# Rotary embedding as one dense tile, and a third buffer of queries and keys, in a hybrid attention layer

## The edit

- Queries and keys are copied from PSUM in f32 to a staging tile (ScalarE), and from there in bf16 to their place (GpSimd), not turned.
- The 16 rotary rows of both heads, all 2048 tokens, go to DRAM and come back as two tiles of 128x512 (the rows, and the rows with their halves exchanged). GpSimd multiplies one by the sine table, VectorE the other by the cosine table and adds them, and the bf16 result goes by DMA over the unturned rows. Each step comes a set number of dense chunks after the one before.
- The permutation matmuls, and the full-size tables, are gone.
- A third pair of query and key buffers: window w computes those of window w + 2. The first two windows' are computed in the stage that normalises x.
- The gates of A are computed in windows 0 to 3 and 8 to 10 straight into za; what is left at the end of a half is a reciprocal and two GpSimd multiplications per 512 columns. For the last pair these lie in B's first group.
- Window 10 holds the memory keys and values and most of B's values, window 11 the rest and B's first queries and keys. The pieces of the bias table start in window 11 (the load of the first included, which stood before window 0), then two in B's first group and three in each of the next three.

```diff
-        add("GA%d" % hf, w_in[:, OFF_GA + 256 * hf:OFF_GA + 256 * hf + 256], 8)
+                if g == 1 and s == 2:
+                    add("GA%d" % hf, w_in[:, OFF_GA + 256 * hf:OFF_GA + 256 * hf + 256], 8)
...
-        ropeC = multi[:, 0:4096].bitcast(F32)
-        ropeS = multi[:, 4096:8192].bitcast(F32)
+        stg = [multi[:, 4096 * i:4096 * i + 4096].bitcast(F32) for i in range(2)]
+        qTs.append(multi[:, 4096:6144])
+        kTs.append(multi[:, 6144:8192])
+        SLOT = [(0, 2, 1)[w % 3] for w in range(12)]
...
+        rots = [multi[:, 11264:11776], rp[:, 0:256].bitcast(BF16)]
...
+        def qk_chunks(w, which, si=0, lags=(5, 9, 2)):
...
+                def c1(tb=tb, bx=bx):
...
+                    mm_group(b, lambda c: wv[:, c, jj * 128:jj * 128 + 128], lambda c: hT[:, c, sl], 4, 8, [wk])
+                    sch.op("act", lambda e: e.activation(out=st[:, sl], in_=banks[b][:, :], func=AF.Copy),
+                           reads=[bkey(b)], writes=[("st", si, tb)])
+                    sch.op("pool", lambda e: e.tensor_copy(out=dst[:, sl], in_=st[:, sl]),
+                           reads=[("st", si, tb)], writes=[(dn, slot, tb)])
+                    if tb == 3:
+                        if jj == 1:
+                            wq.release(idx[wname])
+                        put()
+                        later(lags[0], take)
+                out_ += [c0, c1]
+
+            def put():
+                prs = []
+                for d0, r0, r1 in ((0, 0, 16), (16, 0, 8)):
+                    for h in range(2):
+                        prs.append((scr[h, d0:d0 + r1 - r0, :, :],
+                                    st[64 * h + r0:64 * h + r1, :].rearrange("p (tb n) -> p tb n", tb=4)))
+                sch.dmas("sp", prs, reads=[("st", si, tb) for tb in range(4)], writes=[("scrR", which)],
+                         semkey="rw%d" % which)
+
+            def take():
+                for u in (1, 0):
+                    sch.dma("sp", out=TU[:, u, :], in_=scrR[which][:, 8 * u:8 * u + 16, :], reads=[("scrR", which)],
+                            writes=[("TU", which, u)], semkey="rr%d%d" % (which, u))
+                later(lags[1], turn)
+
+            def turn():
+                for (e_, u, tab, tk) in (("pool", 1, ropeS, "ropeS"), ("dve", 0, ropeC[:, :], "ropeC")):
+                    sch.op(e_, lambda e: e.tensor_tensor(out=TU[:, u, :], in0=TU[:, u, :], in1=tab, op=ALU.mult),
+                           reads=[tk, ("TU", which, u)], writes=[("TU", which, u)])
+                later(lags[2], give)
+
+            def give():
+                sch.op("dve", lambda e: e.tensor_tensor(out=rot, in0=TU[:, 0, :], in1=TU[:, 1, :], op=ALU.add),
+                       reads=[("TU", which, 0), ("TU", which, 1)], writes=[("rot", which)])
+                for tb in range(4):
+                    sch.dmas("sp", [(dst[64 * h:64 * h + 16, tbsl(tb)], rot[32 * tb + 16 * h:32 * tb + 16 * h + 16, :])
+                                    for h in range(2)], reads=[("rot", which)], writes=[(dn, slot, tb)],
+                             semkey="ro%d%d" % (which, tb))
+            return out_
...
-            def late():
...
-                sch.op("pe", lambda pe: pe.matmul(banks[by][:, :], lhsT=perm[:, :], rhs=qbs[iq], start=True,
-                                                  stop=True), reads=[("qb", iq), "perm"], writes=[bkey(by)])
-                sch.op("dve", lambda e: e.tensor_tensor(out=t2[:, :], in0=banks[by][:, :], in1=ropeS[:, sl],
-                                                        op=ALU.mult), reads=[bkey(by), ("ropeS", 0), ("ropeS", 1)], writes=[("t2", i2)])
-                sch.op("pool", lambda e: e.tensor_tensor(out=dst[:, sl], in0=t1[:, :], in1=t2[:, :], op=ALU.add),
-                       reads=[("t1", i1), ("t2", i2)], writes=[(dn, slot, tb)])
...
+        fill = v0[6] + v0[7]
+        also(fill, 0, alias2)
+        for w_ in range(2):
+            fill += qk_chunks(1, w_)
+        todo += [(15, f_) for f_ in fill]
...
-        ebr_load()
+        mem_ch = [km_chunk(0), vm_chunk(0), km_chunk(1), vm_chunk(1)] + [f_ for kp in range(8) for f_ in vB_chunks(0, kp)]
+        gl = [[f_ for jj in range(2) for tb in range(4) for f_ in ga_chunks(hf, jj, tb)] for hf in range(2)]
+        ga = [gl[0][0:4], gl[0][4:8], gl[0][8:12], gl[0][12:16], [], [], [], [], gl[1][0:6], gl[1][6:12], gl[1][12:16], []]
+        qk0B = [qkB_chunk(0, w_, tb) for w_ in range(2) for tb in range(4)]
         for w in range(12):
             hf, g, jj = subs[w]
-            dense = []
-            if w < 11:
-                dense = interleave(qk_jobs(w + 1), v_list(w), 3)
...
+            if w < 10:
+                v_ = v_list(w)
+                dense = qk_chunks(w + 2, 0) + spread(v_[:4], ga[w][:len(ga[w]) // 2])
+                dense += qk_chunks(w + 2, 1) + spread(v_[4:], ga[w][len(ga[w]) // 2:])
...
+            elif w == 10:
+                dense = mem_ch[:4] + spread(mem_ch[4:16], ga[w])
             else:
-                for i in range(2):
-                    dense += [km_chunk(i), vm_chunk(i)]
-                for kp in range(8):
-                    dense += vB_chunks(0, kp)
+                sch.inherit("rp", ("rot", 1))
+                ebr_load()
+                dense = mem_ch[16:] + qk0B
                 for n in range(5):
-                    dense.insert(4 * n + 3, ebr_half)
+                    dense.insert(3 * n + 1, ebr_half)
...
-        drain_pv(0)
-        pre = [qkB_chunk(0, w_, tb) for tb in range(4) for w_ in range(2)]
-        for n_ in range(4):
-            pre.insert(3 * n_ + 1, ebr_half)
-        for f_ in fin_list(1, 1, pre, 0):
-            f_()
...
             if gi < 4:
-                for k_ in range(2):
-                    dense.insert(3 * k_ + 2, ebr_half)
+                for k_ in range(3 if gi else 2):
+                    dense.insert(2 * k_ + 1, ebr_half)
+            if gi == 0:
+                fin_in(1, 1, dense, (len(dense) + 6) // len(items) + 1, 1, 3, 0)
```

More of the change, by code:

```diff
@@ L105, in dma, with dmas @@
         self.eng[e].dma_start(out=out, in_=in_).then_inc(d[0], 16)
+        tok = ("d_" + semkey, d[0], d[1], "dma_" + semkey)
+        self.commit(tok, reads, writes)
+        return tok
+    def dmas(self, e, pairs, reads=(), writes=(), semkey=None):
+        self.deps(e, reads, writes)
+        if semkey not in self.dsem:
+            self.dsem[semkey] = [self.nc.semaphore("d_" + semkey).__enter__(), 0]
+        d = self.dsem[semkey]
+        for out, in_ in pairs:
+            d[1] += 16
+            self.eng[e].dma_start(out=out, in_=in_).then_inc(d[0], 16)
         tok = ("d_" + semkey, d[0], d[1], "dma_" + semkey)
@@ L428, in build @@
         scrB = [nc.dram_tensor("scrB%d" % i, [2, 512], F32).ap() for i in range(3)]
+        scrR = [nc.dram_tensor("scrR%d" % i, [8, 24, 512], F32).ap() for i in range(2)]
         def wkeys(k):
@@ L446, in rc_join, with later, chunk @@
                         reads=[("scr", sem)], writes=[skey + (h,)] + ([skey] if h else []), semkey=sem + "2%d" % h)
+        due = []
+        nch_ = [0]
+        def later(n, f_):
+            due.append((nch_[0] + n, len(due), f_))
+            due.sort(key=lambda a: a[:2])
+        def chunk(f_):
+            f_()
+            nch_[0] += 1
+            while due and due[0][0] <= nch_[0]:
+                due.pop(0)[2]()
         def v_half(wname, slot, kp, u, tok0, stp, last):
@@ L477, in vB_chunks, with tbsl, c0 @@
             return [v_half("B%dv" % hf, hf, kp, u, 128 * (2 * kp + u), 1, kp == 7) for u in range(2)]
-        def rope_chunks(hf, g, jj, which, tb):
-            slot = jj
+        def qk_chunks(w, which, si=0, lags=(5, 9, 2)):
+            hf, g, jj = subs[w]
+            slot = SLOT[w]
             wname = "A%d%d%s" % (hf, g, "qk"[which])
             dst, dn = ((qTs[slot], "qT"), (kTs[slot], "kT"))[which]
+            st, TU, rot = stg[si], TUs[which], rots[which]
+            scr = scrR[which].rearrange("(tb h) r n -> h r tb n", h=2)
+            out_ = []
+            def tbsl(tb):
+                return slice(tb * 512, (tb + 1) * 512)
+            for tb in range(4):
+                bx = []
+                def c0(tb=tb, bx=bx):
+                    wv, wk = wq.get(idx[wname])
+                    bx.append(dbank(True))
+                    mm_group(bx[0], lambda c: wv[:, c, jj * 128:jj * 128 + 128], lambda c: hT[:, c, tbsl(tb)], 0, 4,
+                             [wk] + hkeys(4 * tb, 4))
+                def c1(tb=tb, bx=bx):
+                    wv, wk = wq.get(idx[wname])
+                    b, sl = bx[0], tbsl(tb)
+                    held.discard(b)
+                    mm_group(b, lambda c: wv[:, c, jj * 128:jj * 128 + 128], lambda c: hT[:, c, sl], 4, 8, [wk])
[30 more added lines that the diff above has]
+                       reads=[("TU", which, 0), ("TU", which, 1)], writes=[("rot", which)])
+                for tb in range(4):
```

(116 more changed lines are left out.)

70 lines of the change are left out of this document (26 added, 44 removed).

## The computation

```python
h = _rmsnorm(x, g_pre)
parts = split(h @ w_in)
for g, (window, dilation) in enumerate(((128, 1), (512, 4), (2048, 16))):   # branch A
    q = _rope_partial(_heads(parts[3*g], 8), pos)        # 8 heads of 64
    k = _rope_partial(_heads(parts[3*g+1], 8), pos)
    v = _heads(parts[3*g+2], 8)
    o, l = _dilated_attention(q, k, v, dilation, (window // 2) // dilation)
out_a = sum over g of softmax(lse)[g] * o[g]
out_b = _neighbourhood_attention(q_b, k_b, v_b, rpb)     # branch B
out_c = _cross_attention(q_c, k_m, v_m)                  # branch C
y = sum over branches of sigmoid(gates) * ((out * silu(g)) @ w_branch)
x = x + _rmsnorm(y @ w_out, g_post)

def _rope_partial(t, pos):          # only the first 16 of 64 dimensions turn
    t1, t2 = t[..., :8], t[..., 8:16]
    rot = concat([t1*cos - t2*sin, t2*cos + t1*sin])
    return concat([rot, t[..., 16:]])
```

## Baseline

| | before |
|---|---|
| time, median of 3 runs | 1130.67 us (1127.47 to 1131.49) |
| profiled execution: its own time | 1139.68 us |
| its span, slowest core | 1138.3 us (cores 1115.2 to 1138.3) |
| TensorE busy | 1007.8 us (89%) |
| VectorE busy | 507.8 us (45%) |
| ScalarE busy | 509.3 us (45%) |
| GpSimd busy | 381.9 us (34%) |
| DMA | 77.30 MB, mean 68 GB/s |
| chain that ended last | PE 64%, DMA 15%, DVE 5%, issue 5%, ACT 4%, POOL 4% |

### Profiler output for the unedited kernel

How to read it: one execution, slowest core, us unless ns; L and a number is a source line. 1 busy time by engine, 2 the same in 40 slices (tenths; PEclk the granted TensorE clock), 3 DMA queues, 4 the chain that set the end, 5 groups by cost and what they waited for, 6 DMA issues and landing times.

```text
span 1138.3 us, 19759 instructions; the slowest of 8 cores (1115.2 to 1138.3 us)
## 1 busy us (share of the span) xinstructions
PE 1007.8 (89%) x6256; PEld 497.6 (44%) x6256; DVE 507.8 (45%) x761; ACT 509.3 (45%) x764; POOL 381.9 (34%) x334
## 2 busy tenths in 40 slices
PE   2669999999999999678969998887879999999996
PEld 2444555555555544443333533332334444444442
DVE  3475457566644778123324434343222222222266
ACT  3565654333456444334545566555312222222474
POOL 1034343344663444356422122212243434333200
PEclk9799999999999999889979999999989999999998
DMA  9887122131351305925222143413440408010187
GB/s 174 256 121 72 20 28 30 19 38 40 39 75 20 39 4 55 123 52 86 56 51 48 30 76 57 76 33 64 67 65 1 56 2 111 1 20 1 70 282 260
DMA packets 82789, 77.30 MB, mean 68 GB/s; under 512 B 14784, under 2 KB 71104, under 8 KB 82112
## 3 DMA queue, kind: packets, MB, share of 16 engines
q0 software_dynamic: 55200, 30.41, 23.3%
q1 hardware_dynamic: 27488, 45.63, 14.0%
HBM read 97.64 MB, written 8.59 MB: 93 GB/s over the span
## 4 chain that ended last, share of the span: by engine, by line
PE 64%; DMA 15%; DVE 5%; issue 5%; ACT 4%; POOL 4%; SPq 2%; DVEq 0%; ACTq 0%; POOLq 0%
PE psall L416 30%; PE psall L335 21%; PE psall L767 3%; PE psall L820 3%; DMA scrB<-rcB 3%; DMA rp<-rpbg 3%; SPq L105 2%; DMA rcB<-t 2%; DMA xs<-x 2%; PE psall L1072 2%; DMA ring<-w_in 2%; DMA rcB<-tX 2%; POOL multi L676 1%; PE psall L511 1%; DMA out<-on 1%
## 5 line engine op out<-in xcount | busy, mean ns | idle before, releaser
L416 PE MATMUL psall<-hT,ring 128*128 128x512 bf16 x1536 | 372.9, 384 | 1.5 <-ACT vA L459 1.0
L416 PEld LDWEIGHTS psall<-hT,ring 128*128 128x128 bf16 x1536 | 141.7, 99 | 177.1 <-issue 36.4
L335 PE MATMUL psall<-hT,ring 128*128 128x512 bf16 x768 | 182.6, 381 | 1.1 <-DVE rcB L439 1.1
L1193 ACT ACTIVATE sg<-psall,mb_sb 128x512 f32<-128x512 f32 x96 | 66.3, 690 | 189.4 <-PE psall L335 179.5
L1204 DVE TENSOR_TENSOR tt<-psall,sg 128x512 f32<-128x512 f32 x96 | 66.1, 692 | 187.1 <-ACT sg L1193 165.1
L416 PE MATMUL psall<-ring,hT 128*128 128x256 bf16 x1024 | 140.1, 287 | 5.6 <-ACT vA L459 4.8
L416 PEld LDWEIGHTS psall<-ring,hT 128*128 128x128 bf16 x1024 | 109.8, 118 | 39.0 <-issue 17.6
L515 POOL TENSOR_TENSOR qT<-t,t 128x512 bf16<-128x512 f32 x48 | 65.3, 1361 | 181.5 <-DVE t L513 133.5
L335 PEld LDWEIGHTS psall<-hT,ring 128*128 128x128 bf16 x768 | 75.4, 98 | 93.2 <-issue 3.7
L503 DVE TENSOR_TENSOR t<-psall,multi 128x512 f32<-128x512 f32 x96 | 66.2, 690 | 99.0 <-ACT multi L498 88.4
L776 ACT ACTIVATE pA<-psall 128x896 bf16<-128x896 f32 (+1 forms) x80 | 78.0, 975 | 66.3 <-PE psall L767 51.7
(11 more groups left out here) (107 smaller groups left out, 1120.4 us busy)
## 6 DMA issues: line engine op xcount, KB each, us to landing
ring<-w_in POOLq DMA_DIRECT2D x44, 512.0 KB, 7.9
xs<-x SPq DMA_DIRECT2D x16, 512.0 KB, 5.3
out<-on SPq DMA_DIRECT2D x16, 512.0 KB, 4.0
t<-scrB SPq DMA_DIRECT2D x44, 128.0 KB, 2.9
accn<-x SPq DMA_DIRECT2D x8, 512.0 KB, 12.1
accd<-x SPq DMA_DIRECT2D x8, 512.0 KB, 7.8
accd<-scrA SPq DMA_DIRECT2D x8, 512.0 KB, 6.5
rp<-rpbg SPq DMA_DIRECT2D x16, 224.0 KB, 3.1
```

Of the source, the lines that this page charges most:

```text
L335: m = pe.matmul(banks[bank_i][0:ncols, 0:n_], lhsT=wv[:, c, col0:col0 + ncols], rhs=r, start=(c == 0), stop=(c == nchunk - 1))
L416: m = pe.matmul(banks[bank][:, cols], lhsT=lhs_fn(c), rhs=rhs_fn(c), start=(c == 0), stop=(c == 7))
L1193: sch.op("act", lambda e: e.activation(out=sgs[b][:, :], in_=banks[b][:, :], func=AF.Sigmoid, bias=mb_sb[:, b * 8 + nch:b * 8 + nch + 1]), ...
```

## Measured

Run time went up by 3.3%.

The changed kernel takes 1167.8 us against 1129.1 us before, median of four runs each: ratio 1.033, interval 1.029 to 1.038. It is slower.

The account below looks back on a forecast made before the run. TensorE was taken to bound the kernel where the change acts. Gains of 35 + 16 + 2 = 53 us from 1130.7 gave 1078 us, range 1058 to 1104; faster 0.91, same 0.04, slower 0.05.

Parts of the forecast that it names:

- 53 us of gain: Whole kernel: 35 us from removed permutation matmuls, 16 from filled late stretches and 2 from the x stage.
- the other side: Slower outcome: the rotary rows' three transfers, with in-order queues between, exposed in each window; chance of slower 0.05.
- a window's lead of 30 us: Branch A: queries and keys ready a whole window ahead, some 30 us, making exposed rotary transfers unlikely.
- the rival: Rotary rows' transfers exposed, 9 us in each of ten windows: 90 us against 53, about 1168 us; slower 0.05.
- 35 at its share: Branch A: removing 96 permutation matmuls frees 36.4 us of TensorE, at its 97% share about 35 us.
- Filling the stretch without attention and the last windows: 455 to 541 us: A's gates and B's keys and queries fill idle TensorE, gaining 16 of 26 us.
- the x stage gives 2: x stage: may give 2 us more, since VectorE loses the rotary there.
- Work moved between ScalarE, VectorE and GpSimd: Windows of branch A: moving work between these engines does not shorten the time, as TensorE bounds there.

## Looking back

### Why the prediction was wrong

The kernel became 39 us slower, and not faster, because of the round trip of the rotary rows through DMA, by far the most of it the write-back: with all its transfers left out the changed kernel took 1112.1 us instead of 1167.8, with the write-back alone left out 1128.8, with the load alone left out 1154.3. These 56 us (61 by the ratios to the kernel before, timed beside each) stand against 23 us that the missing permutation matmuls gave, where the prediction had 53 us of gain and no cost.

1. *The time ends on the other side only if the round trip is exposed at the start of each window, and a window's lead of 30 us makes that unlikely.* This is the step that failed. I asked whether the rows come in time for their last reader, and mostly they do: TensorE's scores waited 9.9 us once for a write-back. I named the in-order queues, but priced only landings, and did not ask who stands in line on the way. The round trip is three transfers (a store to DRAM, a load, a write-back) with two arithmetic steps between, issued on SP's queue, which also issues the softmax reciprocal's transfers, and every step waits at the head of an in-order queue. In one window, 292 to 333 us on core 7, eight write-backs hold SP for 6 us, the reciprocal and the next tile go out behind them, and VectorE waits 15 us for the tile with TensorE's accumulation behind it. SP itself then waits until 317 us for VectorE's sum, the turned rows, and issues eight more write-backs, and ScalarE waits 14 us for the store behind them, with its exponentials in line. With the write-backs left out that store left at 302 us instead of 324. In 285 to 342 us TensorE was busy 42 us where it had been 55, at a mean granted clock of 0.85 of full speed where it had been 1.00. The Trainium skill, "DMA: Bandwidth & Descriptors" (Anatomy of one DMA — SWDGE (gpsimd) path), says that a semaphore wait happens on the issuing sequencer before dispatch; SP's wait for the sum until 317 us, with a store behind it whose data had been ready since 302 us, agrees.

   That 1168 us stood as the time of the rival is luck of its arithmetic: it set 90 us of cost, 9 us in each of ten windows, against 53 us of gain, and the runs show 61 against 23 by the ratios. On core 7 the transfers added 10 us to the x stage, 39 to A and 9 to B.

2. *The permutations are worth 36.4 us of TensorE, 35 at its share.* Mis-sized: the mechanism was right, and the kernel before without these 96 matmuls took 1112.3 us against 1135.2, 23 us. The row's 379 ns is the duration of one matmul, and neighbours overlap; in the timeline the next starts 0.21 us later. The Trainium skill, "TensorE: Matmul & The Clock Gate" (Step-by-step: what each phase is for), gives 215.7 ns from one matmul of 512 columns to the next; the trace agrees.

3. *Filling the stretch without attention and the last windows is worth 16 us, and the x stage gives 2.* Nothing came of it: the changed kernel without the rotary's transfers and the kernel before without permutations do the same TensorE work and took the same time (ratios 0.979 and 0.980, each within about 1%). Branch A became 30 us shorter, but the x stage, which now holds the second window's queries and keys, 13 us longer and B 18.5. The gap I counted as lost was closed, and what stood in it, the end of the half and the bias table, now stands in B. One hole of 9.9 us in B was read in the run without transfers: GpSimd waits 11.3 us for the last pair's reciprocal with a piece of the table behind it, ScalarE 16.5 us for the table's next load, and TensorE for exponentials in line behind that. The rest of the 18.5 us was not isolated; with the table's loads on GpSimd's queue, where the wait for the reciprocal stands as well, the changed kernel took 1185.6 us.

4. *Work moved between ScalarE, VectorE and GpSimd does not change the time.* Right: the changed kernel without the rotary's transfers has 99 us less VectorE work than the kernel before without permutations, and the same time.

So the sum that the runs give is: permutations -2.0%, order 0, transfers +5.4%, together the +3.3% that was measured, in place of my -4.7%. Each of the three is known to about 1%.

What stays open: of the write-back's 39 us, how much is issue time (192 write-backs at 0.574 us, 110 us of SP's queue) and how much SP's wait for the sum in front of them (66.6 us between 60 and 500 us). A write-back in fewer transfers, or on a queue that nothing else uses, was not tried. Single repairs did not pay: with the store on ScalarE's queue the ratio to before was 1.029 (1.020 to 1.038), with the multiplications at the end of a half later 1.039 (1.024 to 1.054); the store moved and the rotary's multiplications later gave 1.019 (1.012 to 1.027).

### What to carry to other kernels

A result that is ready a whole stage ahead can still cost, if its way there has steps that wait at the head of in-order queues: write out, for each queue the new work passes, what stands behind it. Price moved work on TensorE by the spacing of starts in the timeline, not by the mean duration of a group. When a change trades arithmetic for many small transfers, count their issue time in the one queue that issues them, and see whose transfers wait behind.

### What the runs showed of the hardware

- A write-back of 16 KB (16 partitions, from one SBUF tile to another) takes 0.57 us of SP's queue to issue, longer than the 0.33 us of a load of 224 KB of the bias table in the same kernel. The Trainium skill, "DMA: Bandwidth & Descriptors" (Issuing engines are not separate DMA queues), calls the time to initiate a DMA usually small relative to the DMA; here it is 0.57 us beside median landings of 1.8 to 3.3 us, and eight of them cost more queue time than one lands in.
- Moving a transfer off a crowded queue moved the wait: with the store of the rotary rows on ScalarE's queue ScalarE's waits for it fell from 66 to 27 us, with no change in the time, while TensorE's waits for emptied accumulators rose from 9.0 to 15.3 us and for a write-back from 9.9 to 16.3.
- In the changed kernel the granted clock fell where TensorE stood still in pieces of 6 to 9 us: 0.85 of full speed (2.4 GHz) in the mean of 285 to 342 us and 0.82 in 512 to 541 us, against 1.00 in the full stretch of 455 to 512 us. The matmuls behind a hole were slower: eight of 128 columns took 0.64 us behind the hole at 305 us and 0.41 ahead of it. Holes are not the only cause: with the store on ScalarE's queue cores 4 and 5 were granted 0.86 in 125 to 285 us, where TensorE was busy 158 us and more of 160, and the other six cores 1.00.
